# Rounded and split score products, a shuffled rotary swap and softplus in pieces in a hybrid decoder layer

## The edit

Queries and keys of stick-breaking attention are evicted as a rounded part (ScalarE) and a remainder (VectorE), and those of differential attention are split in the same way after the rotary; the scores become three fp32r passes. The rotary swap becomes a shuffle across partitions on VectorE, so a round has twelve units. The softplus of a head is made in three separate calls with other work between them. The memory probabilities are scaled on ScalarE instead of VectorE, the memory output comes ahead of the differential one in the last tile, the value sum waits for one head at a time, and ScalarE runs a one-column Ln before it waits for the differential output.

```diff
-UNITS = [SBQ, SBK, SBV, DFQ, "turn_sb", DFK, "swap_q", "swap_k", DFV, MXQ, "turn_df", MXK, MXV, "turn_mx"]
+UNITS = [SBQ, SBK, SBV, DFQ, "turn_sb", DFK, DFV, MXQ, "turn_df", MXK, MXV, "turn_mx"]
...
+ROPE, HALF = HD // 4, HD // 8
+PARTNER = [(r + HALF) % ROPE if r < ROPE else r for r in range(32)]
...
@@ TensorE: project
-                if seg in ("swap_q", "swap_k"):
-
-                    raw = UNITS.index(DFQ if seg == "swap_q" else DFK)
-                    pe.wait_ge(unit_used, i * NU + raw + 1 + 2)
-                    mm = pe.matmul(out[:, :], swap_perm, df_raw[seg == "swap_k"], start=True, stop=True)
-                    mm.then_inc(unit_done, 1)
-                    return
...
@@ TensorE: z_block
-                pe.matmul(out[:, 0:WIDTH[kb]], sb_kT[r, kb * P:(kb + 1) * P], sb_qT[r, kb * P:T],
-                          start=True, stop=False)
+                q, k = ([m[j][r, :] for m in (sb_hi, sb_lo)] for j in range(2))
+                triple(out[:, 0:WIDTH[kb]], [m[:, kb * P:(kb + 1) * P] for m in k], [m[:, kb * P:T] for m in q],
+                       start=True, stop=False)
...
@@ TensorE: stick_sum
-                pe.wait_ge(weights_ready, i * 2 * NT + 2 * NT)
                 for a in range(2):
+                    pe.wait_ge(weights_ready, i * 2 * NT + (a + 1) * NT)
...
@@ TensorE: df_scores
-                pe.matmul(SCORE[n % 2][:, 0:w], df_raw[0][r, t * P:w], df_raw[1][r, 0:w], start=True, stop=False)
+                q, k = ([hi_lo[j][r, :] for hi_lo in (df_hi, df_lo)] for j in range(2))
+                if t == 0 and m == 0:
+                    pe.wait_ge(df_split, i * 2 + 2)
+                triple(SCORE[n % 2][:, 0:w], [part_[:, t * P:w] for part_ in q], [part_[:, 0:w] for part_ in k],
+                       start=True, stop=False)
...
@@ TensorE: softmax_part (weigh_values is cut into weigh_df and weigh_mx)
-                        weigh_values(i, t - 1)
+                        weigh_df(i, t - 1)
+                        weigh_mx(i, t - 1)
                 turn(i, NT - 1)
                 fill(NT - 1, 1 if ahead else 0)
-                weigh_values(i, NT - 1)
+                if ahead:
+                    weigh_mx(i, NT - 1)
...
@@ TensorE: stick_part, and first_scores now ends with project(i, 5)
-                project(i, 5, 1)
                 z_block(i, 1, 0)
                 z_block(i, 1, 1)
                 project(i, 6)
                 z_block(i, 1, 2)
+                z_block(i, 1, 3)
                 project(i, 7)
-                z_block(i, 1, 3)
-                project(i, 8)
                 stick_block(i, 0, 0)
                 stick_block(i, 0, 1)
+                project(i, 8)
                 project(i, 9)
-                project(i, 10)
                 stick_block(i, 0, 2)
                 stick_block(i, 0, 3)
+                project(i, 10)
+                stick_block(i, 1, 0)
+                stick_block(i, 1, 1)
                 project(i, 11)
-                stick_block(i, 1, 0)
-                project(i, 12)
-                stick_block(i, 1, 1)
                 stick_block(i, 1, 2)
-                project(i, 13)
                 stick_block(i, 1, 3)
                 stick_sum(i)
...
@@ ScalarE
+            def round_sb(i, j):
+                act.wait_ge(unit_done, i * NU + j + 1)
+                act.activation(sb_hi[j][:, :], PROJ[j][:, :], ACT.Copy, scale=(QSCALE, 1.0)[j]).then_inc(sb_rounded, 1)
+            def round_df(i, j):
+                act.wait_ge(roped, i * 2 + j + 1)
+                act.activation(df_hi[j][:, :], df_raw[j], ACT.Copy).then_inc(df_rounded, 1)
...
+            def softlog(i, a, blocks=()):
 
                 act.wait_ge(abs_ready, i * 2 + a + 1)
                 act.activation(soft_log[a], soft_log[a], ACT.Exp).then_inc(act_step, steps.add())
+                for kb in blocks:
+                    save_z(i, a + 1, kb)
                 act.wait_ge(act_step, steps.value())
                 act.activation(soft_log[a], soft_log[a], ACT.Ln, bias=one).then_inc(softlog_ready, 1)
...
-                for a in range(2):
-                    for kb in range(2 * (1 - a), NT):
-                        save_z(i, a, kb)
-                    softlog(i, a)
+                save_z(i, 0, 2)
+                save_z(i, 0, 3)
+                softlog(i, 0, (0, 1))
+                save_z(i, 1, 2)
+                save_z(i, 1, 3)
+                round_df(i, 0)
+                softlog(i, 1)
+                round_df(i, 1)
                 for a in range(2):
                     for kb in range(NT):
                         stick_weights(i, a, kb)
                 for t in range(NT):
-                    for j in range(3):
-                        softmax_exp(i, t, j)
+                    softmax_exp(i, t, 0)
+                    softmax_exp(i, t, 1)
+                    if ahead and 0 < t < 3:
+                        round_sb(i + 1, t - 1)
+                    softmax_exp(i, t, 2)
+                    act.wait_ge(exprec_ready, i * NT + t + 1)
+                    act.activation(mx_p[t % 2], mx_p[t % 2], ACT.Copy,
+                                   scale=exprec[:, 3 * t + 2:3 * t + 3]).then_inc(mx_probs_ready, 1)
                 if ahead:
                     save_z(i + 1, 0, 0)
                     save_z(i + 1, 0, 1)
 
+                act.activation(ln_warm[:, :], one, ACT.Ln)
...
+            round_sb(0, 0)
+            round_sb(0, 1)
...
@@ VectorE: unit
-                if seg in (SBQ, DFQ):
-                    dst = sb_qT if seg == SBQ else df_raw[0]
-                    dve.tensor_scalar(dst, src[:, :], QSCALE, None, ALU.mult).then_inc(unit_used, 1)
+                if seg in (SBQ, SBK):
+                    j = u
+                    dve.wait_ge(sb_rounded, i * 2 + j + 1)
+                    dve.scalar_tensor_tensor(sb_lo[j][:, :], src[:, :], (QSCALE, 1.0)[j], sb_hi[j][:, :].bitcast(F32),
+                                             ALU.mult, ALU.subtract).then_inc(unit_used, 1)
+                elif seg == DFQ:
+                    dve.tensor_scalar(df_raw[0], src[:, :], QSCALE, None, ALU.mult).then_inc(unit_used, 1)
                 elif seg == MXQ:
                     dve.tensor_scalar(mx_qT, src[:, :], MXSCALE, None, ALU.mult).then_inc(unit_used, 1)
-                elif seg in ("swap_q", "swap_k"):
-                    raw = df_raw[seg == "swap_k"]
-                    dve.tensor_tensor(swapped, src[:, :], rope_sin, ALU.mult).then_inc(unit_used, 1)
-                    then(dve.tensor_tensor(raw, raw, rope_cos, ALU.mult))
-
-                    dve.wait_ge(unit_used, i * NU + u + 1 + 2)
-                    then(dve.tensor_tensor(raw, raw, swapped, ALU.add))
                 elif seg in (MXK, MXV):
                     dve.tensor_copy(mem_kT if seg == MXK else swapped[:, 0:M], src[:, 0:M]).then_inc(unit_used, 1)
                 elif seg == "turn_mx":
                     dve.tensor_copy(mem_v, src[:, 0:M]).then_inc(unit_used, 1)
                 else:
-                    dst = {SBK: sb_kT, SBV: swapped, DFK: df_raw[1], DFV: swapped, "turn_sb": sb_v, "turn_df": df_v}[seg]
+                    if seg == DFV:
+                        dve.wait_ge(roped, i * 2 + 2)
+                    dst = {SBV: swapped, DFK: df_raw[1], DFV: swapped, "turn_sb": sb_v, "turn_df": df_v}[seg]
                     dve.tensor_copy(dst, src[:, :]).then_inc(unit_used, 1)
+            def rope(i, j):
+                raw = df_raw[j]
+                dve.wait_ge(unit_used, i * NU + UNITS.index((DFQ, DFK)[j]) + 1 + 2)
+                if j == 1:
+                    dve.wait_ge(roped, i * 2 + 1)
+                dve.tensor_tensor(df_turned[j], raw, rope_cos, ALU.mult)
+                then(dve.stream_shuffle(swapped, raw, PARTNER))
+                then(dve.tensor_tensor(swapped, swapped, rope_sin, ALU.mult))
+                dve.tensor_tensor(raw, df_turned[j], swapped, ALU.add).then_inc(roped, 1)
+            def rest_of_df(i, j):
+                dve.wait_ge(df_rounded, i * 2 + j + 1)
+                dve.tensor_tensor(df_lo[j][:, :], df_raw[j], df_hi[j][:, :].bitcast(F32),
+                                  ALU.subtract).then_inc(df_split, 1)
...
-            def take_softplus(i, a):
+            def add_softplus(i, a):
                 dve.wait_ge(softlog_ready, i * 2 + a + 1)
                 then(dve.scalar_tensor_tensor(softplus[a], sb_aT[a], 0.0, soft_log[a], ALU.max, ALU.add))
 
+            def round_softplus(a):
                 then(dve.tensor_copy(softplus_hi[a][:, :], softplus[a]))
+            def rest_of_softplus(a):
...
@@ VectorE: probabilities
-                then(dve.reciprocal(exprec[:, c:c + 3], expsum[:, c:c + 3]))
+                dve.reciprocal(exprec[:, c:c + 3], expsum[:, c:c + 3]).then_inc(exprec_ready, 1)
+                dve.wait_ge(exprec_ready, i * NT + t + 1)
                 then(dve.tensor_scalar(p1, p1, exprec[:, c + 1:c + 2], neg_lam[:, :], ALU.mult, ALU.mult))
```

(73 more changed lines are left out.)

## What the kernel has to compute

```python
def stick_breaking_attention(q, k, v):           # 8 heads of 64, in blocks of 128 queries
    ...
        z = jnp.einsum('bhqd,bhkd->bhqk', q_blk, k, preferred_element_type=jnp.float32) * scale
        causal = key_pos[None, :] < qpos[:, None]
        log_beta = jax.nn.log_sigmoid(z)
        log_one_minus = jnp.where(causal, jax.nn.log_sigmoid(-z), 0.0)
        rest = lax.cumsum(log_one_minus, axis=log_one_minus.ndim - 1, reverse=True) - log_one_minus
        a = jnp.where(causal, jnp.exp(log_beta + rest), 0.0)
        return jnp.einsum('bhqk,bhkd->bhqd', a.astype(v.dtype), v)

def apply_partial_rotary(x, cos, sin):           # first 16 of 64 dimensions, halves of 8
    ...
    rot = jnp.concatenate([x1 * cos - x2 * sin, x2 * cos + x1 * sin], axis=-1).astype(x.dtype)
    return jnp.concatenate([rot, xp], axis=-1)

def differential_attention(q, k, v, lam):        # 4 heads, two maps each
    ...
        s = jnp.einsum('bhmqd,bhmkd->bhmqk', q_blk, k, preferred_element_type=jnp.float32) * scale
        s = jnp.where(key_pos[None, :] <= qpos[:, None], s, -jnp.inf)
        p = jax.nn.softmax(s, axis=-1)
        attn = p[:, :, 0] - lam * p[:, :, 1]
        return jnp.einsum('bhqk,bhkd->bhqd', attn.astype(v.dtype), v)

def reference(...):
    proj = h @ w_in[l]                           # q, k, v of both, q of the memory attention
    ...
    o_sb = stick_breaking_attention(...); o_df = differential_attention(...)   # o_df then RMS-normed
    o_mx = memory_cross_attention(...)           # 4 heads of 128 over 256 memory tokens
    merged = gated sum of the three branches
    x = layer_norm(DEEPNORM_ALPHA * x + merged @ w_out[l], ...)
    ffn = peer_ffn(x, ...)                       # 8 heads x 16 experts gathered for each token
    x = layer_norm(DEEPNORM_ALPHA * x + ffn, ...)
```

## Baseline

| what | before |
|---|---|
| median of 3 runs | 1964.82 us (1960.78 to 1966.58) |
| profiled execution: time, span | 1964.4 us, 1962.4 us |
| TensorE matmul busy | 1675.6 us (85%) |
| VectorE busy | 1268.5 us (65%) |
| ScalarE busy | 493.2 us (25%) |
| GpSimd busy | 860.9 us (44%) |
| TensorE, VectorE busy in 100 to 150 us | 48.15, 27.77 us |
| TensorE, VectorE busy in 200 to 250 us | 42.69, 30.45 us |
| TensorE, VectorE busy in 250 to 300 us | 48.89, 22.42 us |

### Its profile

How to read it: one execution, slowest core, us unless ns; L and a number is a source line. 1 busy time by engine, 2 the same in 40 slices (tenths; PEclk the granted TensorE clock), 3 DMA queues, 4 the chain that set the end, 5 groups by cost and what they waited for, 6 DMA issues and landing times.

```text
span 1962.4 us, 17936 instructions
## 1 busy us (share of the span) xinstructions
PE 1675.6 (85%) x5216; PEld 911.8 (46%) x5216; DVE 1268.5 (65%) x3064; ACT 493.2 (25%) x1248; POOL 860.9 (44%) x718
## 2 busy tenths in 40 slices
PE   8998999899999699787798788778879878887776
PEld 5766666578888344333233333333323323332222
DVE  8554545533336786776676777677676677777766
ACT  3332414121111322222222222222222222222221
POOL 3333333667784444333443443333344343343341
PEclk9999998999999999999999999899999999999999
DMA  5111111133333999999999999999999999999995
GB/s 209 63 45 53 53 53 43 49 107 113 117 130 145 411 375 423 423 422 423 422 423 423 422 424 423 422 423 423 412 415 424 423 420 423 414 423 420 409 413 231
DMA packets 94252, 603.05 MB, mean 307 GB/s; under 512 B 10720, under 2 KB 12000, under 8 KB 27232
## 3 DMA queue, kind: packets, MB, share of 16 engines
q0 software_dynamic: 73728, 536.90, 65.8%
q1 hardware_dynamic: 20448, 65.27, 9.3%
HBM read 600.04 MB, written 2.10 MB: 307 GB/s over the span
## 4 chain that ended last, share of the span: by engine, by line
DMA 43%; PE 36%; DVE 11%; issue 6%; ACT 2%; POOL 1%; SPq 0%; DVEq 0%; POOLq 0%; ACTq 0%
DMA region_a<-in_uv,ids 28%; PE bank L1051 10%; DMA rows_x<-in_uv,ids 7%; DMA rows_m<-in_uv,ids 7%; PE bank L655 6%; PE bank L656 6%; PE bank L657 6%; DVE region_a L1807 2%; PE bank L1022 2%; ACT region_b L1265 1%; PE bank L753 1%; PE bank L711 1%; PE bank L737 1%; POOL region_a L573 1%; DVE rows_x L1807 1%
## 5 line engine op out<-in xcount | busy, mean ns | idle before, releaser
L1051 PE MATMUL bank<-region_a,region_b 128*128 128x512 f32 x1360 | 651.5, 617 | 143.7 <-ACT region_b L1265 143.6
L573 POOL DMA_INDIRECT region_a<-in_uv,ids x340 | 349.4, 1028 | 523.7 <-PE bank L1051 446.2
L1807 DVE CUSTOM_DVE_ANT_0 region_a<-region_a,oT 128x1024 f32<-128x1024 f32 x340 | 416.4, 1226 | 230.2 <-DMA region_a<-in_uv,ids 229.5
L1051 PEld LDWEIGHTS bank<-region_a,region_b 128*128 128x128 f32 x1360 | 253.6, 195 | 517.0 <-issue 262.9
L1265 ACT ACTIVATE region_b<-const,act_w 128x128 f32<-128x128 f32 x510 | 176.8, 394 | 817.2 <-DVE act_w L1742 817.2
L1051 PE MATMUL bank<-rows_x,region_b 128*128 128x512 f32 x344 | 166.1, 617 | 47.3 <-ACT region_b L1265 47.3
L1051 PE MATMUL bank<-rows_m,region_b 128*128 128x512 f32 x344 | 162.2, 606 | 34.1 <-ACT region_b L1265 33.9
L518 POOL TENSOR_SCALAR w_hi<-region_a 128x1024 fp32r<-128x1024 f32 x63 | 69.5, 1103 | 262.2 <-PE bank L657 218.9
L655 PE MATMUL bank<-xT_hi,w_hi 128*128 128x512 f32 x416 | 172.3, 414 | 7.3 <-DVE xT_lo L1358 6.1
L657 PE MATMUL bank<-xT_hi,w_lo 128*128 128x512 f32 x416 | 166.0, 399 | 0.0
L656 PE MATMUL bank<-xT_lo,w_hi 128*128 128x512 f32 x416 | 165.9, 399 | 0.0
(11 more groups left out here) (242 smaller groups left out, 2110.7 us busy)
## 6 DMA issues: line engine op xcount, KB each, us to landing
region_a<-in_w_mix SPq DMA_DIRECT2D x35, 512.0 KB, 3.2
region_a<-in_w_gate SPq DMA_DIRECT2D x24, 512.0 KB, 5.8
region_b<-in_w_query SPq DMA_DIRECT2D x8, 1024.0 KB, 9.0
region_a<-in_w_out SPq DMA_DIRECT2D x15, 512.0 KB, 3.3
region_b<-in_w_br SPq DMA_DIRECT2D x24, 256.0 KB, 2.6
region_a<-in_uv,ids POOLq DMA_INDIRECT x340, 18.3
region_b<-in_xT SPq DMA_DIRECT2D x8, 256.0 KB, 5.3
region_a<-in_x SPq DMA_DIRECT2D x2, 1024.0 KB, 6.8
```

The costliest lines, as they stand in the source:

```text
L573: pool.indirect_dma_start(row_slot(n), None, uv_d, bass.IndirectOffsetOnAxis(ap=ids[:, t, e:e + 1], axis=0)).then_inc(row_loaded[n % RING] ...
L1051: mm = pe.matmul(VSUM[t % 2][c][:, :], diag[:, n % RING, :], row_slot(n)[:, D + c * 512:D + (c + 1) * 512], start=(e == 0), stop=(e == TOP ...
L1807: ins = dve.tensor_tensor_reduce(row_slot(n)[:, 0:D], row_slot(n)[:, 0:D], x1[:, t, :], 1.0, 0.0, ALU.mult, ALU.add, hid[:, t, e:e + 1])
```

## Timing with the edit

The kernel now needs 1.4% less time.

The changed kernel takes 1939.01 us (median of 4 runs, 1938.52 to 1939.40) beside 1964.15 us of the kernel before in the same comparison: 25.1 us less, ratio 0.9858 with a 95% interval of 0.9841 to 0.9876. The profiled execution has a span of 1936.5 us against 1962.4 us.

What follows compares the result with a forecast made beforehand. It took TensorE to bound the four mixer rounds: 6.8 us of its work removed plus 4.2 us, half of 8.5 us of waits, made 11 us a round, 44 over four, so 1921 us, between 1900 and 1944.

Steps and rivals of the forecast that it cites:

- TensorE sets the pace of the rounds: Four mixer rounds: TensorE busy 42 to 48 us of nearly every 50; what leaves it or its waits shortens the whole.
- Swap products: Rotary in each mixer round: two TensorE products of 1.08 us go, less their overlap 2.0 us a round.
- Score products: Both attentions' score blocks: three rounded passes replace float32 pairs, 0.69 for 1.12 us at 512 columns; 4.8 us a round.
- Waits and the clock behind them: TensorE each round: 5.5 us before memory keys, 1.0 behind memory output's copy, likely 2 from slower passes; 4.2 counted.
- the half: Only 4.2 of 8.5 us a round counted, as the second head's last sums still come behind VectorE.
- VectorE's sum hardly moves: VectorE each round: three 0.7 us operations per swap become four, two remainders come in, four memory scalings leave; total hardly changes.
- a memory scaling: VectorE in each mixer round: four memory scalings of 0.8 us each go to ScalarE.
- all four rounds gain alike: Mixer rounds: 11 us saved in each, 44 over four.

## Afterwards

### Why the prediction was right in direction, and where it counted too much

The kernel became faster by 25.1 us. The main cause is the order of the work around the second head's softplus, on TensorE and VectorE together. With the memory query, and the turned differential values behind it, evicted late again, the new kernel took 1959.5 us, so 20.5 of the 25.1 us were gone. The order alone, put into the kernel before on both engines, brought 9.7 us; put in on VectorE alone it brought nothing (1971.6 us beside 1964.1 us), as the memory query was not made yet when VectorE came for it. The shuffle alone brought nothing either (1970.3 us beside 1964.1 us). So the gain is one of the parts together: TensorE loses the swap products and makes the memory query early, and VectorE can then evict it ahead of the softplus. How the part that the order alone does not bring divides between the swaps and the smaller waits was not isolated; the memory scaling on ScalarE, the memory output's place and the early Ln were not run alone.

The prediction counted 11 us a round and four equal rounds, 44 us, and said 1921 us within 1900 to 1944 us. A round ends in the trace with four transposes that stand alone on one line, here called the closing transposes. Point by point:

- That TensorE sets the pace of the rounds, and that what it loses there moves the end: right. The last closing transposes came 24.5 us earlier and the experts 25.8 us earlier.
- Swap products, 2.0 us a round: they are gone from the trace, and that is the size by their rows. The shuffle alone in the kernel before took 2.9 us from the last three rounds together and added 7.6 us to the first, so in the whole time it bought nothing.
- Score products, 4.8 us a round: this term was mis-sized. It scaled the pace of a long row of equal passes, 0.23 us at 512 columns, to blocks of three (and by its own figures a head comes to 1.1 us and not 1.2). In the trace three passes take 0.89 us at 512 columns (1.06 us as float32) and 0.49 us at 128 columns (0.42 us as float32), so the saving is 1.2 us a round. With float32 scores put back the kernel took 1938.9 us against 1939.0 us.
- Waits and the clock behind them, half of 8.5 us, 4.2 us a round: the number is near, the reason for the half is not what the trace shows, so that is partly luck. In the second and third round TensorE's waits that the profile names fell from 16.7 to 8.0 us, 4.35 us a round. The wait before the memory keys, 5.5 us, went whole. What came back is not the wait before the second head's last sums that the half allowed for (0.2 us in one of the two rounds), but a new one of 3.5 us before the transposes of the differential values.
- These two rounds together fell from 184.7 to 166.8 us, 18 us, of which waits are 8.7, swaps 4.0 and scores 2.4 by the rows; the remaining 3 us fit the higher mean clock (0.98 and 0.96 granted in the two rounds, 0.96 and 0.93 before) and were not isolated.
- That VectorE's sum hardly moves, because operations of 0.7 us replace others of 0.7 us: this step failed. The rotary's operations now read and write SBUF while GpSimd splits weights, and those that met it took 2.50 and 2.73 us instead of 0.7, the minimum that begins the second head's softplus 3.69 us instead of 1.49. VectorE's busy time in the second and third round rose from 96.7 to 106.4 us. In the third round it had no idle time from 215.5 to 248.1 us, and in every round it made TensorE wait 3.5 us for the differential values. With GpSimd's subtraction cut to 8 of 1024 columns that wait went and the kernel took 1913.2 us. With the same cut in the kernel before, VectorE's busy time in these rounds hardly differs between the two (85.4 us before, 86.9 us after): the sum was right for the operations by themselves and left out what they meet. The 0.8 us that it gave a memory scaling is such a mean too: 0.35 us by itself in the third round, 4.67 us for one that met GpSimd in the fourth.
- That all four rounds gain alike: this failed in the first. It ended 2.4 us later than before. In the kernel before, the first round's wait before the memory keys was 0.6 us where the next two had 5.5 us, so there was little to win, and the changed kernel paid its 3.5 us there too. The order alone, on both engines or on VectorE, and the shuffle alone also made the first round longer, by 4.3 to 7.6 us. With GpSimd's subtraction cut in both kernels the first round ended 7.6 us earlier, so meetings of VectorE with GpSimd took most of what it should have gained.

In sum: 44 us less about 2 us in each of three rounds and about 13 us in the first leaves the 24.5 us that the closing transposes show. With GpSimd's subtraction cut in both kernels the change is worth 39.0 us (1952.2 to 1913.2 us): by this measure 13.9 of the 18.9 us that were missing went into VectorE standing behind GpSimd. How the meetings would fall with another order of the rotary was not tried.

### What to carry to other kernels

When work moves to VectorE, price it by what runs on GpSimd at that moment, not by its mean elsewhere: operations between two SBUF tensors took up to four times their length here, while evictions from a bank kept theirs. A new eviction order has to be made on both sides; moving only the eviction moved the wait here (4.8 us in the place of 5.5). Short blocks of matmuls are priced from short blocks in the trace, not from the pace of a long run. Rounds that do the same work need not gain alike: here the first lost 2.4 us while the other three won 26.9, so compare them one by one.

### What the runs showed of the hardware that was not expected

- A VectorE operation on SBUF that meets GpSimd's subtraction is not slowed in proportion, it stands still. In the changed kernel's four rounds nine of the rotary's operations met one; each ended 0.54 to 0.56 us after GpSimd had ended (0.69 us by itself). The minimum ended 1.35 us after it in three rounds (1.49 us by itself). GpSimd stands too: its subtraction took 3.52 us instead of 2.40 us where VectorE's remainder of the softplus ran as it began.
- The shuffle of 128x512 float32 took 0.74 to 0.76 us in all eight cases of the changed kernel, where the other three operations of the rotary reached 2.1 to 2.9 us. Only one of the eight ran while GpSimd subtracted (0.75 us at 50.67, the subtraction from 50.28 to 53.01).
- Three rounded passes of 64 rows cost more than one float32 pair at 128 columns (0.49 us against 0.42 us).
